# Two pairs of an up projection that multiply centred rows before the LayerNorm is finished

## The chip, the cores and the metric

The kernel runs as one program on all 8 cores of one Trainium2 chip, each core with its own slice of the sequence. Nothing is exchanged between the cores. The metric is device time in microseconds of the slowest core.

Each core has five engines with their own instruction streams, which wait for each other only by semaphores: TensorE (PE; its weight loads are listed apart as PEld), VectorE (DVE), ScalarE (ACT), GpSimd (POOL) and SyncE (SP), which here issues the weight DMAs. An fp32 matmul appears in the trace as two matmul records, so a pair of 16 matmuls has 32.

## The reference

One layer of an encoder trunk over 1024 tokens of width 1024: a token mixer, a cross-attention into 256 memory tokens, and a gated MLP with a causal convolution of three taps, each followed by `LayerNorm(alpha * x + h)`. The part that matters here is the end of the layer:

```python
def _layer_norm(x, g, b):
    mu = jnp.mean(x, axis=-1, keepdims=True)
    var = jnp.mean(jnp.square(x - mu), axis=-1, keepdims=True)
    return (x - mu) * lax.rsqrt(var + LN_EPS) * g + b

def _conv_ffn(x, w_up, conv_w, conv_b, w_down):
    a, g = jnp.split(x @ w_up, 2, axis=-1)
    a = causal_depthwise_conv(a, conv_w, width=3) + conv_b
    return (jax.nn.gelu(a) * g) @ w_down

x = _layer_norm(DN_ALPHA * x + _memory_cross_attention(x, ...), ln_g[l, 1], ln_b[l, 1])
x = _layer_norm(DN_ALPHA * x + _conv_ffn(x, ...), ln_g[l, 2], ln_b[l, 2])
```

`w_up` is 1024 by 5632 (2816 convolved columns and 2816 gate columns), `w_down` is 2816 by 1024, all fp32.

## The kernel before, in words

Each core owns 128 tokens and computes 130 (`OWN`): the two tokens ahead of its own feed the convolution (`HALO`). Activations lie with the 1024 features on partitions, as 8 tiles `[128, 130]`, so `rt`, `sq` and `xf` are `[128, 8, 130]`. On core 0 the two tokens ahead don't exist; `dve_ln_mask` multiplies their columns with 0 there and with 1 on the others (`DC[:, 6:7]`).

The order of work of each engine is written out by hand. Weights of all stages come in slots of 1 MB through 14 buffers of SBUF. SP issues the loads in slot order; each waits until the pair that last used its buffer is done. A *pair* is 256 output columns: two halves `f` of 128 columns, each a sum over 8 feature tiles in one PSUM bank. Stages around the change, in PE's order:

- `xo`, 4 pairs: the output projection of the cross-attention. DVE adds the residual into `rt` (L1808).
- The second LayerNorm (`lns[1]`). PE multiplies `rt` with a matrix of 1/1024, which leaves every token's mean on all partitions (L877). DVE subtracts it in two halves of four tiles (L898, semaphore `centred`). ACT squares each half (L939, `squared`). PE sums the squares in the same way (L887, `var`). DVE adds epsilon (L906), ACT takes the root (L945), DVE takes the reciprocal and refines it in four steps (L908 to L912), which gives `rstd` in `LNT`. DVE multiplies half 0 of `rt` with it and POOL half 1 (both L926). DVE applies weight and offset to the tiles of half 0 (L917), ACT to those of half 1 (L951), and DVE masks the two halo columns of each half (L960, semaphore `masked`).
- `up`, 22 pairs (L498): a pair's half 0 is a tile of 128 convolved columns, half 1 the tile of their gates. The first waits for `masked` 1 ahead of feature tile 0 and for `masked` 2 ahead of tile 4. Between pairs 1 and 2 PE turns `xf` for the last residual (`pe_turn_residual`, L1051), also behind `masked` 2; ACT copies that out (L1058). Behind each pair DVE makes the convolution from PSUM in three steps (L1872, L1874 twice), ACT the Gelu (L1418), and DVE multiplies with the gates in PSUM (L1879), which empties the bank. The pairs go round four banks, so pair `i` waits until pair `i - 4` is emptied.
- `down`, 4 pairs of 22 matmuls (L1068), then the last LayerNorm, by rows, and the store.

Of the kernel before, what the change touches and what calls it, by code (L numbers as in the profile page):

```python
# [21 lines left out]
ALU = mybir.AluOpType  # L22
ACT = mybir.ActivationFunctionType
# [3 lines left out]
P = 128  # L27
D = 1024
S = 1024
KD = D // P  # L30
# [4 lines left out]
QN = S // CORES  # L35
HALO = 2
OWN = QN + HALO
# [9 lines left out]
XH_HEADS = 4  # L47
# [44 lines left out]
PAIR_PIECE = {m: pcs for m, (_, _, pcs) in enumerate(PAIR_LIST)}  # L92
# [4 lines left out]
def ring_place(q):  # L97
    return q % RING


EXTRA_HOMES = ((7, PAIR0["cao"]), (8, PAIR0["km"] - 1), (9, PAIR0["km"] - 1), (10, PAIR0["km"] - 1), (11, PAIR0["km"] - 1),
               (12, PAIR0["vl"]), (13, PAIR0["xo"]))

# [139 lines left out]
def hybrid_layer(nc, xT, x_own, memT, w_slots, w_ff, b_ff, b_cols, su_bias, valid_u, valid_k, fox_halo_mask,  # L243
                 ca_mask, ca_halo_mask, halo_on, g_row, b_row, back_count, lam_re, lam_im, log_dt, b_re, b_im, c_re, c_im,
                 ssm_d, rel, rel_halo, conv, ln_cols, cum_scratch, out):
    with ExitStack() as ctx:
# [3 lines left out]
        def at(name, kb, cols, dt=F32):  # L250
            return nc.alloc_sbuf_tensor_at(name, [P, cols], dt, offset=base + int(kb * KB))
# [26 lines left out]
        CONV, LNC = at("CONV", 185.75, FF_TILES * 4), at("LNC", 186.125, 4 * KD)  # L278
        DC = at("DC", 186.375, 8)
        MX = at("MX", 186.5, 8)  # L280
# [40 lines left out]
        XF = at("XF", 44.5, KD * OWN)  # L321
        LNT = at("LNT", 49.5, 4 * OWN)
        HP = at("HP", 112.5, FF_TILES * QN)
        CV, GL = at("CV", 62, 2 * QN), at("GL", 63, 2 * QN)
        YT, XFT = at("YT", 149.5, D), at("XFT", 153.5, D)
        GROW, BROW = at("GROW", 157.5, D), at("BROW", 161.5, D)
# [8 lines left out]
        v3 = lambda t, k, n: t[:, :].rearrange("p (k n) -> p k n", k=k)  # L335
        v4 = lambda t, k, c, n: t[:, :].rearrange("p (k c n) -> p k c n", k=k, c=c)
        xh, xl = v3(XH, KD, NX), v3(XL, KD, NX)
        oxp, hp = v3(OXP, KD, OWN), v3(HP, FF_TILES, QN)
        gates, tg = v3(GATES, 24, OWN), v4(TG, 2, 2, OWN)
        uown, qf, qc, of, oc = (v3(t, PAIRS, OWN) for t in (UOWN, QF, QC, OF, OC))  # L340
        rt, sq, xf, qx, mgd, xres = (v3(t, KD, OWN) for t in (RT, SQ, XF, QX, MGD, XRES))
        ktf, ktc, vf, vc = v3(KTF, PAIRS, S), v3(KTC, PAIRS, CAK), v3(VF, 8, HALF), v3(VC, 6, HALF)
        pt = v4(PT, 2, 8, OWN)
        vt = v4(VT, ST, 2, VN)
        utok = v3(UTOK, NPB, HALF)
        pair_out = lambda m, w=OWN: bank(PAIR_BANK[m])[:, 0:2 * w].rearrange("p (f n) -> p f n", f=2)
# [11 lines left out]
        def raw_piece(q):  # L358

            return RAWS[HOME[q // 2]][:, q % 2 * PC:(q % 2 + 1) * PC]  # L360
# [9 lines left out]
        pair_done, pr_act, pr_dve = sem("pair_done"), sem("pair_emptied_by_act"), sem("pair_emptied_by_dve")  # L370
# [66 lines left out]
        def wait_banks(eng, m):  # L437

            if PAIR_BEFORE[m] is not None:
                eng.wait_ge(*emptied(PAIR_BEFORE[m]))  # L440

        def wait_loaded(pe, m):

            for n in sorted({q // 2 for q in PAIR_PIECE[m]}):
                pe.wait_ge(raw[HOME[n]], 16 * loads_before(n))
# [35 lines left out]
        def wait_pair(eng, m):  # L481

            eng.wait_ge(pair_done, m + 1)

        def pe_pair(pe, m, x, ready=None):


            dst = pair_out(m)
            nk = x.shape[1]
            wait_banks(pe, m)  # L490
            wait_loaded(pe, m)
            for f in range(2):
                for k in range(nk):
                    if ready and f == 0 and k % 4 == 0:
                        pe.wait_ge(*ready(k // 4))
                    w = raw_piece(PAIR_PIECE[m][k // 4])
                    c0 = k % 4 * 256 + f * P
                    mm = pe.matmul(dst[:, f, :], w[:, c0:c0 + P], x[:, k, :], start=(k == 0), stop=(k == nk - 1))  # L498
            mm.then_inc(pair_done, 1)


        def pe_su_bias(pe, j):

# [390 lines left out]
        def dve_ln_begin(dve, which, x, w):  # L894
            ln = lns[which]
            dve.wait_ge(ln["mean"], 1)
            for h in range(2):
                dve.tensor_tensor(x[:, halves_of(h), :], x[:, halves_of(h), :],  # L898
                                  bank(0)[:, 0:w].unsqueeze(1).to_broadcast([P, 4, w]),
                                  ALU.subtract).then_inc(ln["centred"], 1)  # L900

        def dve_ln_end(dve, which, x, y, w, chain):
            ln = lns[which]
            t = lambda j: LNT[:, j * OWN:j * OWN + w]
            dve.wait_ge(ln["var"], 1)
            dve.tensor_scalar(t(0), bank(1)[:, 0:w], EPS[which], None, ALU.add).then_inc(ln["veps"], 1)  # L906
            dve.wait_ge(ln["sqrt"], 1)
            chain(dve.reciprocal(t(2), t(1)))  # L908
            chain(dve.tensor_tensor(t(3), t(2), t(2), ALU.mult))
            chain(dve.tensor_tensor(t(3), t(3), t(0), ALU.mult))  # L910
            chain(dve.tensor_scalar(t(3), t(3), -0.5, 1.5, ALU.mult, ALU.add))
            dve.tensor_tensor(t(2), t(2), t(3), ALU.mult).then_inc(ln["rstd"], 1)  # L912
            dve.wait_ge(ln["rstd"], 1)
            ln_normalise(dve, which, x, w, 0).then_inc(ln["normed0"], 1)
            dve.wait_ge(ln["normed0"], 1)
            for k in range(4):
                sc = dve.tensor_scalar(y[:, k, :], x[:, k, :], ln_col(which, 0, k), ln_col(which, 1, k), ALU.mult,  # L917
                                       ALU.add)
            sc.then_inc(ln["scaled0"], 1)

        def ln_col(which, c, k):

            return LNC[:, (2 * which + c) * KD + k:(2 * which + c) * KD + k + 1]
# [10 lines left out]
        def act_ln_begin(act, which, x, x2, w):  # L934
            ln = lns[which]
            act.activation(WARM[:, :], DC[:, 5:6], ACT.Sqrt)
            for h in range(2):
                act.wait_ge(ln["centred"], h + 1)
                act.activation(x2[:, halves_of(h), :], x[:, halves_of(h), :], ACT.Square).then_inc(  # L939
                    ln["squared"], 1)  # L940

        def act_ln_sqrt(act, which, w):
            ln = lns[which]
            act.wait_ge(ln["veps"], 1)
            act.activation(LNT[:, OWN:OWN + w], LNT[:, 0:w], ACT.Sqrt).then_inc(ln["sqrt"], 1)  # L945
# [48 lines left out]
        def dve_x_normalise(dve, u):  # L994
            r = slice(0, P)
            dve.wait_ge(xa["exp"], u + 1)
            dve.reciprocal(x_col(r, 3, u), x_col(r, 2, u)).then_inc(xa["rsum"], 1)
            dve.wait_ge(xa["rsum"], u + 1)
            x = x_prob(u)[r, :]
            dve.tensor_scalar(x, x, x_col(r, 3, u), None, ALU.mult).then_inc(xa["p"], 1)  # L1000
# [38 lines left out]
        def act_x_values(act, h):  # L1039
            act.wait_ge(xa["pv"], h + 1)  # L1040
            act.activation(oxp[:, 2 * h:2 * h + 2, :], x_out(h), ACT.Copy).then_inc(xa["out"], 1)
# [222 lines left out]
        def _(act):  # L1264
# [139 lines left out]
            for u in range(XH_HEADS + 1):  # L1404
# [3 lines left out]
                if u == 2:  # L1408
                    after_pair(PAIR0["vl"])
            act_x_values(act, XH_HEADS - 1)  # L1410
            act_ln_begin(act, 1, rt, sq, OWN)
            act_ln_sqrt(act, 1, OWN)
            act_ln_scale(act, 1, rt, xf, OWN)
            for i, m in enumerate(STAGE_PAIRS["up"]):
# [10 lines left out]
        def _(pe):  # L1425
# [116 lines left out]
            for i, m in enumerate(STAGE_PAIRS["up"]):  # L1542
                if i == 2:
                    pe_turn_residual(pe)
                pe_pair(pe, m, xf, lambda i: (lns[1]["masked"], i + 1))
            for m in STAGE_PAIRS["down"]:
                pe_down(pe, m)

# [2 lines left out]
        def _(dve):  # L1551
# [8 lines left out]
            def chain(ins):  # L1560
                count["dv"] += 1
                ins.then_inc(dv, 1)
                dve.wait_ge(dv, count["dv"])
# [292 lines left out]
                dve_x_max(dve, u)  # L1856
            for u in range(XH_HEADS + 1):
                dve_x_normalise(dve, u)
            for m in STAGE_PAIRS["xo"]:
                after_pair(m)  # L1860
            dve_ln_begin(dve, 1, rt, OWN)
            dve_ln_end(dve, 1, rt, xf, OWN, chain)
            dve_ln_mask(dve)
            for i, m in enumerate(STAGE_PAIRS["up"]):
                ps = pair_out(m)
                cv = CV[:, i % 2 * QN:(i % 2 + 1) * QN]
                tap = lambda n: CONV[:, 4 * i + n:4 * i + n + 1]
                wait_pair(dve, m)
                for n in range(3):
                    x_ = ps[:, 0, 2 - n:2 - n + QN]  # L1870
                    if n == 0:
                        ins = TS(cv, x_, tap(2), tap(3), ALU.mult, ALU.add)  # L1872
                    else:
                        ins = STT(cv, x_, tap(2 - n), cv, ALU.mult, ALU.add)  # L1874
                    ins.then_inc(conv_step, 1 if n < 2 else 2)
                    if n < 2:
                        dve.wait_ge(conv_step, 4 * i + n + 1)
                dve.wait_ge(gelu_done, i + 1)
                TT(hp[:, i, :], GL[:, i % 2 * QN:(i % 2 + 1) * QN], ps[:, 1, HALO:OWN], ALU.mult).then_inc(pr_dve, 1)  # L1879
            for m in STAGE_PAIRS["down"]:  # L1880
                after_pair(m)
            dve_rows(dve, chain)
# [96 lines left out]
```

## Time and profile before

| What | Before |
|---|---|
| Time, median of 3 runs | 657.38 us (656.37 to 657.72) |
| The profiled execution's own time | 657.08 us |
| Its span on the slowest core (core 1) | 655.2 us |
| Spans of the 8 cores | 651.2 to 655.2 us |
| TensorE busy | 614.6 us, 94% of the span |
| VectorE busy | 302.7 us, 46% |
| ScalarE busy | 177.4 us, 27% |
| GpSimd busy | 96.0 us, 15% |
| DMA, mean over the span | 166 GB/s |

The span runs from the first to the last instruction of one core; the time of an execution holds in addition what lies around it. Busy shares are averages over stages with different limits. The trace says for each stretch of an engine's idle time which instruction released it, and it gives the chain of work that ended last, followed back from the last instruction. The granted clock is 1.00 where TensorE has its full 2.4 GHz and 0.50 where it has 1.2 GHz. All rows quoted below are of core 1.

### The profile page before, as it was taken

To read this page: it belongs to the slowest core of one execution; us is meant where nothing else is said; L and a number is where in the kernel's file an instruction comes from. 1 tells how busy PE (TensorE), PEld (TensorE's weight loads), DVE (VectorE), ACT (ScalarE), POOL (GpSimd) and SP (SyncE) were. 2 spreads that over 40 slices of the span, in tenths; PEclk is the share of its full clock that TensorE was granted. 3 is DMA by queue.
4 is the path that set the end of the run, shared out by engine and by line. 5 is a ranking of instruction groups with operands and counts; after the bars stand their busy time and mean duration, and the time that the engine had idled before them with its cause. 6 is when DMAs were issued, how large, how long until landed. Compare 5 with 4: busy or idle time off the path is not lost.

```text
span 655.2 us, 11576 instructions; the slowest of 8 cores (651.2 to 655.2 us)
## 1 busy us (share of the span) xinstructions
PE 614.6 (94%) x4851; PEld 568.1 (87%) x4851; DVE 302.7 (46%) x829; ACT 177.4 (27%) x359; POOL 96.0 (15%) x164
## 2 busy tenths in 40 slices
PE   3999999999999899999998998999999599999992
PEld 3899887899999899978897888999989499999882
DVE  2898971638555744134455365232430424343112
ACT  3727223212212100235444342413332210000101
POOL 3300000000342644303222220000100100000001
PEclk9999999999999999999999999999999989999997
DMA  7612121100131103799977547995549638896000
GB/s 211 220 66 69 66 72 59 55 12 2 65 98 66 68 11 124 180 321 324 353 277 231 173 152 232 332 357 217 200 185 276 238 141 305 288 297 257 1 0 32
DMA packets 19607, 108.53 MB, mean 166 GB/s; under 512 B 3346, under 2 KB 4914, under 8 KB 8420
## 3 DMA queue, kind: packets, MB, share of 16 engines
q1 hardware_dynamic: 15408, 97.01, 43.2%
q0 software_dynamic: 3568, 10.73, 5.8%
q8 instruction: 38, 0.62, 0.4%
q10 hardware_dynamic: 580, 0.06, 0.1%
q14 instruction: 13, 0.11, 0.1%
HBM read 107.23 MB, written 0.56 MB: 165 GB/s over the span
## 4 chain that ended last, share of the span: by engine, by line
PE 89%; DVE 6%; ACT 2%; DMA 1%; issue 1%; POOL 0%; POOLq 0%; SPq 0%; DVEq 0%
PE PS L498 30%; PE PS L558 15%; PE PS L566 12%; PE PS L1513 7%; PE PS L1068 6%; PE PS L525 4%; PE PS L758 2%; PE PS L744 2%; PE PS L629 1%; PE PS L640 1%; DVE SB L870 1%; PE PS L600 1%; PE PS L806 1%; DMA RAW<-in_w_slots 1%; PE PS L541 1%
## 5 line engine op out<-in xcount | busy, mean ns | idle before, releaser
L498 PE MATMUL PS<-XF,RAW 128*128 128x130 f32 x832 | 96.2, 279 | 6.0 <-DVE XF L960 6.0
L498 PEld LDWEIGHTS PS<-XF,RAW 128*128 128x128 f32 x832 | 95.8, 194 | 6.3 <-issue 6.3
L558 PE MATMUL PS<-WH,XH 128*128 128x256 f32 x280 | 81.7, 292 | 0.0
L558 PE MATMUL PS<-WL,XH 128*128 128x256 f32 x280 | 79.3, 283 | 0.0
L558 PE MATMUL PS<-WH,XL 128*128 128x256 f32 x280 | 79.2, 283 | 0.0
L498 PE MATMUL PS<-XRES,RAW 128*128 128x130 f32 x512 | 60.8, 278 | 0.0
L498 PEld LDWEIGHTS PS<-XRES,RAW 128*128 128x128 f32 x512 | 59.2, 193 | 1.2 <-issue 1.0
L558 PEld LDWEIGHTS PS<-WH,XH 128*128 128x128 f32 x280 | 53.5, 191 | 3.1 <-ACT VC L579 0.6
L558 PEld LDWEIGHTS PS<-WH,XL 128*128 128x128 f32 x280 | 53.5, 191 | 0.0
L558 PEld LDWEIGHTS PS<-WL,XH 128*128 128x128 f32 x280 | 53.5, 191 | 0.0
L566 PE MATMUL PS<-XH,WH 128*128 128x512 f32 (+1 forms) x128 | 46.9, 366 | 0.0
L566 PE MATMUL PS<-XH,WL 128*128 128x512 f32 (+1 forms) x128 | 46.0, 360 | 0.0
L566 PE MATMUL PS<-XL,WH 128*128 128x512 f32 (+1 forms) x128 | 46.0, 359 | 0.0
L1068 PE MATMUL PS<-RAW,HP 128*128 128x256 f32 x176 | 38.1, 379 | 0.0
L1068 PEld LDWEIGHTS PS<-RAW,HP 128*128 128x128 f32 x176 | 33.4, 190 | 4.5
L852 DVE CUSTOM_DVE_ANT_0 SB<-PS,MB 128x1024 f32<-128x1024 f32 (+1 forms) x16 | 16.4, 1025 | 36.4 <-PE PS L744 20.0
L691 POOL TENSOR_TENSOR YG<-T 128x130 f32<-128x130 f32 x16 | 8.2, 513 | 138.0 <-DVE T L656 138.0
L1872 DVE TENSOR_SCALAR CV<-PS,CONV 128x128 f32<-128x128 f32 x22 | 9.0, 410 | 41.5 <-PE PS L498 41.5
L478 DVE TENSOR_TENSOR WKL<-RAW,WKH 128x1024 fp32r<-128x1024 f32 x16 | 18.9, 1221 | 19.7 <-ACT WKH L471 19.7
L566 PEld LDWEIGHTS PS<-XH,WH 128*128 128x128 f32 x128 | 24.1, 188 | 3.7
L1418 ACT ACTIVATE GL<-CV 128x128 f32<-128x128 f32 x22 | 6.8, 310 | 74.5 <-DVE CV L1874 74.5
L566 PEld LDWEIGHTS PS<-XH,WL 128*128 128x128 f32 x128 | 24.1, 188 | 2.8
(352 smaller groups left out, 1173.3 us busy)
## 6 DMA issues: line engine op xcount, KB each, us to landing
RAW<-in_w_slots SPq DMA_DIRECT2D x87, 1024.0 KB, 6.7
XRAW<-in_xT SPq DMA_DIRECT2D x8, 513.0 KB, 8.1
MB<-cum_scratch POOLq DMA_DIRECT2D x8, 512.0 KB, 14.9
MB<-in_rel POOLq DMA_DIRECT2D x8, 320.0 KB, 5.3
RAW<-in_w_slots SPq DMA_DIRECT2D x8, 128.0 KB, 10.0
MRAW<-in_memT POOLq DMA_DIRECT2D x1, 1024.0 KB, 15.8
XRES<-in_x_own POOLq DMA_DIRECT2D x1, 520.0 KB, 4.6
GROW<-in_g_row POOLq DMA_DIRECT2D x1, 512.0 KB, 9.6
```

What stands on the lines that cost most here:

```text
L478: dve.tensor_tensor(WKL[HOME[n]][:, c], RAWS[HOME[n]][:, c], WKH[i % 2][:, c].bitcast(F32), ALU.subtract).then_inc(wk_lo, 1)
L498: mm = pe.matmul(dst[:, f, :], w[:, c0:c0 + P], x[:, k, :], start=(k == 0), stop=(k == nk - 1))
L525: pe.matmul(bank(block_bank(b))[:, 0:256], x_[:, k, P * b:P * b + P], w0_slice(w_, k), start=(k == 0 and x_ is xh and w_ is wh), stop=False)
L558: mm = pe.matmul(dst[:, 0:256], x_[:, k, p0:p0 + P], w_(q)[:, w], start=(k == 0 and x_ is xh and w_ is wh), stop=(k == KD - 1 and x_ is xl ...
L566: mm = pe.matmul(dst[:, 0:n], w_(q)[:, w], x_[:, k, p0:p0 + n], start=(k == 0 and i == 0), stop=(k == KD - 1 and i == 2))
L691: pool.tensor_tensor(YG[:, g:g + OWN], t4(0), t4(1), ALU.add).then_inc(yadd, 1)
L744: mm = pe.matmul(PS[:, c0:c0 + w], q[r, p, HALO:OWN], keys[r, p, k0 + c:k0 + c + w], start=True, stop=(kind != "fox" or not last))
L758: mm = pe.transpose(turn_bank(u, g)[:, i * P:(i + 1) * P], src[:, col:col + P], IDN[:, :])
L852: dve.tensor_tensor_reduce(prob_tile(u)[:, 0:n], PS[:, c0:c0 + n], bias, 1.0, LOWEST, ALU.add, ALU.max, MX[:, b:b + 1]).then_inc(s_sum, 1)
L1068: mm = pe.matmul(dst, hp[:, k, :], w[:, k % 4 * 256:(k % 4 + 1) * 256], start=(k == 0), stop=(k == FF_TILES - 1))
L1513: mm = pe.matmul(dst[:, f, :], a, b, start=(k == 0 and t == 0), stop=(k == KD - 1 and t == 2))
L1872: ins = TS(cv, x_, tap(2), tap(3), ALU.mult, ALU.add)
```

## The change

For the first two up pairs (`UNSCALED = 2`) the matmul takes another moving operand, `cg`: the centred rows times the LayerNorm weight, `[128, 8, 131]`. Its column 130 holds the LayerNorm offset, so that each output tile has a 131st column with the offset's product. Each output element then needs the token's `rstd` (a factor by column) and that 131st column (an addend by partition); they are put on when DVE empties the pair, on the convolved half ahead of the convolution and on the gates ahead of the last product. The halo mask goes on there too, as a row of ones and of the mask (`ONEM`). `xf` is made as before for pairs 2 to 21 and for the residual.

```diff
+UNSCALED = 2
+        CG, ONEM = at("CG", 35.5, KD * (OWN + 1)), at("ONEM", 61.25, OWN)
+        def pe_unscaled_pair(pe, m):
+            dst = pair_out(m, OWN + 1)
+            wait_banks(pe, m)
+            wait_loaded(pe, m)
+            for f in range(2):
+                for k in range(KD):
+                    if f == 0 and k % 4 == 0:
+                        pe.wait_ge(*((lns[1]["squared"] if k else lns[1]["centred"]), 3))
+                    w = raw_piece(PAIR_PIECE[m][k // 4])
+                    c0 = k % 4 * 256 + f * P
+                    mm = pe.matmul(dst[:, f, :], w[:, c0:c0 + P], cg[:, k, :], start=(k == 0), stop=(k == KD - 1))
+            mm.then_inc(pair_done, 1)
+        def dve_ln_gain(dve):
+            dve.wait_ge(lns[1]["centred"], 1)
+            for k in range(4):
+                cp = dve.tensor_scalar(cg[:, k, 0:OWN], rt[:, k, :], ln_col(1, 0, k), None, ALU.mult)
+            cp.then_inc(lns[1]["centred"], 1)
+        def act_ln_gain(act):
+            for k in range(4, KD):
+                cp = act.activation(cg[:, k, 0:OWN], rt[:, k, :], ACT.Copy, scale=ln_col(1, 0, k))
+            cp.then_inc(lns[1]["squared"], 1)
 # ScalarE
             act_x_values(act, XH_HEADS - 1)
+            act.wait_ge(xa["out"], XH_HEADS)
+            act.activation(cg[:, :, OWN], LNC[:, 3 * KD:4 * KD], ACT.Copy)
             act_ln_begin(act, 1, rt, sq, OWN)
+            act_ln_gain(act)
             act_ln_sqrt(act, 1, OWN)
 # TensorE
-                pe_pair(pe, m, xf, lambda i: (lns[1]["masked"], i + 1))
+                if i < UNSCALED:
+                    pe_unscaled_pair(pe, m)
+                else:
+                    pe_pair(pe, m, xf, lambda i: (lns[1]["masked"], i + 1))
 # VectorE
+            chain(dve.memset(ONEM[:, :], 1.0))
+            chain(TS(ONEM[:, 0:HALO], ONEM[:, 0:HALO], DC[:, 6:7], None, ALU.mult))
             for m in STAGE_PAIRS["xo"]:
                 after_pair(m)
             dve_ln_begin(dve, 1, rt, OWN)
+            dve_ln_gain(dve)
             dve_ln_end(dve, 1, rt, xf, OWN, chain)
...
+                row = ps[:, 0, :]
+                if i < UNSCALED:
+                    ps = pair_out(m, OWN + 1)
+                    row, gate = LNT[:, 0:OWN], LNT[:, (2 * i + 1) * OWN:(2 * i + 1) * OWN + QN]
+                    rstd = LNT[:, 2 * OWN:3 * OWN]
+                    shift = MX[:, 2 * i:2 * i + 2]
+                    dve.tensor_copy(shift.unsqueeze(2), ps[:, :, OWN:OWN + 1])
+                    TT(gate, ps[:, 1, HALO:OWN], rstd[:, HALO:OWN], ALU.mult)
+                    chain(TT(row, ps[:, 0, 0:OWN], rstd, ALU.mult))
+                    chain(STT(row, row, shift[:, 0:1], ONEM[:, :], ALU.add, ALU.mult))
                 for n in range(3):
-                    x_ = ps[:, 0, 2 - n:2 - n + QN]
+                    x_ = row[:, 2 - n:2 - n + QN]
...
-                TT(hp[:, i, :], GL[:, i % 2 * QN:(i % 2 + 1) * QN], ps[:, 1, HALO:OWN], ALU.mult).then_inc(pr_dve, 1)
+                if i < UNSCALED:
+                    STT(hp[:, i, :], gate, shift[:, 1:2], gl, ALU.add, ALU.mult).then_inc(pr_dve, 1)
+                else:
+                    TT(hp[:, i, :], gl, ps[:, 1, HALO:OWN], ALU.mult).then_inc(pr_dve, 1)
```

## Rows read from the trace of the kernel before

**Rows 1.** The page's first part: busy us (share of the span) and instructions of each engine.
```profile
PE 614.6 (94%) x4851; PEld 568.1 (87%) x4851; DVE 302.7 (46%) x829; ACT 177.4 (27%) x359; POOL 96.0 (15%) x164
```

**Rows 2.** The chain that ended last, in time: start us, us, engine and line.
```profile
515.01 2.07 PE PS L887 x16
...
523.05 9.91 PE PS L498 x64
532.96 0.87 PE PS L1051 x8
533.84 71.60 PE PS L498 x640
605.44 38.00 PE PS L1068 x176
```

**Rows 3.** Waits from 480 us on: who waited for whom, us in total, times, longest.
```profile
PE PS L498 <- DVE XF L960: 6.0, 1, 6.0
PE PS L887 <- ACT SQ L939: 1.5, 1, 1.5
PE PS L877 <- DVE RT L1808: 0.5, 1, 0.5
```

**Rows 4.** Busy us of each engine by stretch, granted clock, DMA share, GB/s.
```profile
513.60:515.00 1.40, 0.00 (x0) 0.00 (x0) 1.29 (x2) 0.68 (x2) 0.00 (x0) 1.00 1.03 322
515.00:517.10 2.10, 2.06 (x16) 1.86 (x16) 0.00 (x0) 0.56 (x1) 0.00 (x0) 1.00 0.97 402
520.00:523.00 3.00, 0.00 (x0) 0.00 (x0) 2.80 (x6) 1.19 (x4) 1.70 (x1) 0.74 0.00 0
524.00:526.00 2.00, 2.00 (x11) 2.00 (x10) 0.00 (x0) 0.77 (x1) 0.00 (x0) 0.50 0.00 0
605.00:643.00 38.00, 38.00 (x179) 33.51 (x179) 3.95 (x10) 1.79 (x3) 0.00 (x0) 1.00 0.00 0
```

**Rows 5.** Timelines of DVE, ACT, POOL: start us, us, engine line op [idle <-releaser].
```profile
513.59 1.30 DVE L898 TENSOR_TENSOR RT<-RT,PS 128x520 f32<-128x520 f32 x2 [2.15 <-PE PS L877]
514.32 1.24 ACT L939 ACTIVATE SQ<-RT 128x520 f32<-128x520 f32 x2 [16.47 <-DVE RT L898]
517.43 0.31 ACT L945 ACTIVATE LNT<-LNT 128x130 f32<-128x130 f32 x1 [1.87 <-DVE LNT L906]
520.08 1.70 POOL L926 TENSOR_TENSOR RT<-RT,LNT 128x520 f32<-128x520 f32 x1 [24.64 <-DVE LNT L912]
521.81 1.65 ACT L951 ACTIVATE XF<-RT,LNC 128x130 f32<-128x130 f32 x4 [4.07 <-POOL RT L926]
523.50 0.23 DVE L960 TENSOR_SCALAR XF<-XF,DC 128x8 f32<-128x8 f32 x1 [0.59 <-ACT XF L951]
529.42 0.41 DVE L1872 TENSOR_SCALAR CV<-PS,CONV 128x128 f32<-128x128 f32 x1 [5.69 <-PE PS L498]
531.06 0.29 DVE L1879 TENSOR_TENSOR HP<-GL,PS 128x128 f32<-128x128 f32 x1 [0.38 <-ACT GL L1418]
534.50 1.06 ACT L1058 ACTIVATE XFT<-PS 128x512 f32<-128x512 f32 x2
647.54 3.26 POOL L1111 TENSOR_TENSOR YT<-YT,BROW 128x256 f32<-128x256 f32 x4 [125.77 <-DVE YT L1096]
```

**Rows 6.** Durations by line: ns min/median/max, first and last start us.
```profile
L917 DVE TENSOR_SCALAR XF<-RT,LNC x8: 335/338/1120, 463.0 to 522.3; 128x130 f32<-128x130 f32 x8
L951 ACT ACTIVATE XF<-RT,LNC x8: 479/480/500, 464.1 to 523.0; 128x130 f32<-128x130 f32 x8
L1874 DVE SCALAR_TENSOR_TENSOR CV<-PS,CONV,CV x44: 350/351/353, 529.9 to 606.4; 128x128 f32<-128x128 f32 x44
L1792 DVE SCALAR_TENSOR_TENSOR GATES<-GATES,TG x8: 295/296/1644, 310.4 to 335.2; 128x130 f32<-128x130 f32 x8
```

**Rows 7.** SP's timeline: the first and last weight load behind an up pair.
```profile
529.41 0.33 SPq L1137 DMA_DIRECT2D RAW<-in_w_slots  x1
...
598.31 0.33 SPq L1137 DMA_DIRECT2D RAW<-in_w_slots  x1
```

More of the change, by code:

```diff
@@ L341, in hybrid_layer @@
         rt, sq, xf, qx, mgd, xres = (v3(t, KD, OWN) for t in (RT, SQ, XF, QX, MGD, XRES))
+        cg = v3(CG, KD, OWN + 1)
         ktf, ktc, vf, vc = v3(KTF, PAIRS, S), v3(KTC, PAIRS, CAK), v3(VF, 8, HALF), v3(VC, 6, HALF)
@@ L1878, in _ @@
                 dve.wait_ge(gelu_done, i + 1)
-                TT(hp[:, i, :], GL[:, i % 2 * QN:(i % 2 + 1) * QN], ps[:, 1, HALO:OWN], ALU.mult).then_inc(pr_dve, 1)
+                gl = GL[:, i % 2 * QN:(i % 2 + 1) * QN]
+                if i < UNSCALED:
+                    STT(hp[:, i, :], gate, shift[:, 1:2], gl, ALU.add, ALU.mult).then_inc(pr_dve, 1)
+                else:
+                    TT(hp[:, i, :], gl, ps[:, 1, HALO:OWN], ALU.mult).then_inc(pr_dve, 1)
             for m in STAGE_PAIRS["down"]:
```

## The prediction, made before the changed kernel ran

> **What bounds the kernel now.** I read the page's first part, then the chain in time, the waits, the stretches with their clock, and last the timelines around the second LayerNorm. TensorE is busy 94% of the span [rows 1]; the reader should see that an edit elsewhere can only pay by taking away time in which PE stands or runs slowly. Behind the LayerNorm PE never stands: on the chain the up pairs 2 to 21 are 71.60 us without a gap and the down pairs 38.00 us more [rows 2]. Its long stand from 480 us on is one: 6.0 us ahead of up pair 0, until the mask on `xf` [rows 3]. Two shorter ones lie ahead of it in the same LayerNorm, 0.5 us for the residual add and 1.5 us for the squares [rows 3].
>
> The stand costs twice. Pairs 0 and 1 have 64 matmul records and take 9.91 us; the 640 records after them take 71.60 us, that is 0.1119 each, and 64 at that pace are 7.16 us [rows 2]. The clock says why: it is granted in full while the squares are summed, also through the 1.40 us stretch ahead of it in which PE did nothing, falls during the long stand (0.74 in its last 3 us), and is 0.50 while PE is already at work again at 524 to 526 us [rows 4]. So the stretch from the end of the squares' sum (515.01 + 2.07 = 517.08) to the start of pair 2 (533.84) takes 16.76 us, of which 7.16 for two pairs and 0.87 for the turning [rows 2] are work at the full clock.
>
> **The change part by part.**
>
> *PE's stand before pair 0.* Pair 0 now needs `cg` and no longer `xf`. DVE makes tiles 0 to 3 of it behind its centring, which ends at 513.59 + 1.30 = 514.89 [rows 5]. The nearest row, the tile-wise weight and offset in L917, has 0.34 us each [rows 6]: four take 1.35 us and end at 516.25. ACT makes tiles 4 to 7 behind its squares, which end at 514.32 + 1.24 = 515.56; the nearest row, L951, has four in 1.65 us [rows 5], so they end at 517.2. PE is free at 517.08. It wants tile 0 then and tile 4 after 8 records (0.90 us), at 517.98. Both are there, so the 5.97 us go to nothing, and PE works without a pause from 515.01 on.
>
> From the other side: if DVE's four took L917's dearest value, 1.12 us [rows 6], they would end at 519.4, and PE would stand 2.3 us. That value fell while POOL worked at its half of the rows; POOL has no work here before 520.08 [rows 5], so I take 0.34. If ACT's four did not overlap at all, 0.48 each [rows 6], they would end at 517.5, still ahead of 517.98. Neither can end before the centring, so no gain lies on that side beyond the 5.97 us.
>
> *The LayerNorm's own tail* (L906 to the second mask) goes on beside the two pairs. It starts with the squares' sum, which is no later. DVE's four new instructions lie ahead of L906 in its order and are done at 516.25, ahead of 517.08. ACT's four lie ahead of the root (L945, 517.43) and are done at 517.2; the unoverlapped 517.5 would put the root off by under 0.1 us. So the second mask still ends at 523.50 + 0.23 = 523.73 [rows 5].
>
> *The clock.* PE's longest stand here is now the 1.5 us before the squares' sum, through which the clock held [rows 3, 4]. So I take the full clock for pairs 0 and 1: 7.16 us. The 131st column: by the down matmuls (38.00 us for 176 records of 256 columns, 0.216 each) against 0.1119 for 130 columns [rows 2], a column costs 0.83 ns, and 64 records cost 0.05 us more. Together 7.21 us: pair 0 ends at 520.7, pair 1 at 524.29.
>
> At the same place a rule of the skill speaks against the change. The rows show 130-column outputs at 0.1119 us a record, and there both halves of a bank begin at an even word [rows 2]. The Trainium skill (Advanced Engine Details and Errata, PSUM Cachelines) says that PSUM is written in lines of two fp32 values and that a pattern which does not keep two consecutive elements together slows a matmul significantly. With 131 columns the second half of each pair begins at an odd word. The output is still one run of consecutive words, so I read the rule as not applying; by the rows the sum is 0.05 us, by the rule 32 records are slower, which is a rival below.
>
> *The turning of `xf`* waits for the second mask, 523.73, and PE comes to it at 524.29: 0.56 us of room, no wait. It takes 0.87 us, and pair 2 starts at 525.16 instead of 533.84.
>
> *The eviction of pairs 0 and 1.* It stands behind the second mask in DVE's order, so pair 0, done at 520.7, is first touched at 523.73. Before, a pair took 1.93 us (529.42 to 531.06 + 0.29 [rows 5]). Four instructions are new: the copy of the two addends (0.23, as the mask on 8 columns [rows 5]), two products with `rstd` (0.29 each, as L1879 [rows 5]), addend and mask (0.35, as L1874 [rows 6]); the last product becomes 0.35 instead of 0.29. With the waits between them that is 1.2 us more, 3.1 us a pair. Pair 0 is emptied at 526.9 and pair 1 at 530.0. Who waits: PE's pair 4 wants pair 0's bank at 525.16 + 2 x 3.58 = 532.3 (32 records of 0.1119 are 3.58 us), pair 5 wants pair 1's at 535.9. More than 5 us of room for each, and DVE, at 1.93 of every 3.58 us from then on, has caught up by pair 3. ACT's first two Gelus move with this, and behind them its copy of the turned residual (534.50, 1.06 us [rows 5]), which nothing before the down stage wants. Price: nothing. Were the cover gone, it would be 2.5 us for both.
>
> *What lies before.* ACT's copy of the offset column with its wait for the last cross-attention output, and DVE's two instructions for `ONEM`, are issued while PE runs the xo pairs. ACT then waits 16.47 us ahead of its first square [rows 5]; the Sqrt table that is called for ahead of the squares has that room too. Nothing.
>
> *DMA and SP's queue.* No load is moved in SP's order, but each waits for a pair, and pair 0 is done 8.7 us earlier. The first such load was issued at 529.41 and the last at 598.31 [rows 7]; between 520 and 523 us the DMA engines were idle with every buffer full [rows 4]. So 14 slots lie ahead of PE at the start, and from pair 2 on loads and pairs keep the distance that they had. In the down stage nothing is loaded at all (DMA share 0.00 [rows 4]). Nothing to pay.
>
> *The sum.* 16.76 - 7.21 - 0.87 = 8.68 us earlier for pair 2 and all behind it; 5.97 of it is the stand and 2.70 the clock. What is late next in this stage is the 0.5 and 1.5 us stands, which stay. The profiled execution took 657.08 us: 657.08 - 8.68 = 648.40. The median of the runs is 0.30 us above that execution, which would give 648.70. I forecast 648.5.
>
> **The rivals.**
>
> *A: the LayerNorm's tail ends last.* The turning waits as soon as the second mask is over 0.56 us later than 523.73. If DVE's new four cost 1.12 us each, PE and the tail are 2.3 us late and the time is 650.7. For it: they stand ahead of L906 on an engine that the whole tail goes through. Against it: POOL is idle there [rows 5].
>
> *B: records with an odd output start are slower.* Twice the duration for the 32 records of the second halves would be 3.6 us, 652.0; for all 64 it would be 7.2 us, 655.6. For it: no row shows an odd start. Against it: the words are consecutive. This is what the rule on PSUM lines above would give.
>
> *C: the clock falls all the same,* from the stands of 0.5 and 1.5 us together. Pairs 0 and 1 then keep their 9.91 us: 651.1. Against it: it was 1.00 to the end of the squares' sum [rows 4].
>
> *D: the change does not do what it says,* and pair 0 still waits for the tail, by an order on an engine that I overlooked: 657.1, no change. Against it: its two waits are served by instructions that stand ahead of L906 and L945.
>
> *E, slower:* the evictions. VectorE instructions of this size have taken 1.12 and 1.64 us instead of 0.3 [rows 6]. If all 16 of pairs 0 and 1 took 1.64 us, DVE would need 27 us with the two Gelus and empty pair 1 at 550.7; pair 5 would start 14.8 us late, and the time is 663.2. The point from which the change loses is 544.6, that is 20.9 us for both evictions, against 6.2. Against it: POOL works neither then nor until 647.54 [rows 5].
>
> **How the numbers follow.** Forecast 0.79, A 0.06, B 0.06, C 0.04, D 0.02, E 0.03. What a measurement of this kernel can tell from no change is about 0.2%, 1.3 us. All of the forecast, A, B and C are faster by more: 0.95; D is the same: 0.02; E is slower: 0.03. The forecast's own spread is that of the runs (656.37 - 8.68 = 647.7 for the lowest), a little more below for the cores. Upward the range reaches over A and C, to 651.2; B, D and E stay out, 0.11. So 647.4 to 651.2.
>
> **What would show it.** Right: in the chain in time the squares' sum is followed by 64 records of some 7.2 us with no DVE or POOL piece between, then the turning, and the clock is 1.00 throughout. The wait of up pair 0 for `xf` is gone, the turning waits under 0.1 us, and the first weight load behind an up pair is issued within 4 us of the squares' sum. The two first evictions take some 3.1 us and no later pair waits for a bank. Wrong: a clock of 0.50 in pairs 0 and 1 (C), records there of clearly over 0.113 us at the full clock (B), a wait of PE for `cg` or for the mask (A), or a wait of pair 4 or 5 for DVE (E).

## The result: 648.76 us, and where the 8.6 us went

The changed kernel takes 648.76 us (median of 4 runs, 648.22 to 649.58) against 657.33 us before (4 runs): a ratio of 0.9875, 95% interval 0.9859 to 0.9890. The forecast was 648.5 us. (In some executions of most kernels here, the one before included, two or more cores ran some 3% longer or more; times and ratios below are of the other executions.)

The profiled execution took 649.58 us, span 647.8 us on core 2. TensorE's share hardly moves: that is how a removed stand looks on an engine that is busy 94% of the time [rows 1].

```profile
PE 612.5 (95%) x4851; PEld 565.7 (87%) x4851; DVE 303.0 (47%) x843; ACT 178.5 (28%) x364; POOL 95.9 (15%) x164
```

The chain that ended last, in time (start us, us, engine and line; line numbers of the changed kernel: L894 sums the means, L904 the squares, L516 is the unscaled pairs, L1081 the turning, L501 the other up pairs, L1098 the down pairs):

```profile
512.79 2.07 PE PS L894 x16
...
516.30 2.06 PE PS L904 x16
518.36 7.20 PE PS L516 x64
525.55 0.87 PE PS L1081 x8
526.43 71.60 PE PS L501 x640
598.03 38.00 PE PS L1098 x176
```

Against [rows 2]: there 5.97 us of DVE and ACT lay between the squares' sum and the first pair, here the pair follows at once. From the squares' sum to the end of the down stage the chain is now PE alone. The waits of PE from 480 us on in this LayerNorm, against [rows 3], hold only the two short stands:

```profile
PE PS L904 <- ACT SQ L963: 1.5, 1, 1.5
PE PS L894 <- DVE RT L1844: 0.5, 1, 0.5
```

And the clock, against [rows 4] (busy us of PE, PEld, DVE, ACT, POOL, then granted clock, DMA share, GB/s): 1.00 from the last residual add to the end of the down stage, where it had been 0.74 and 0.50 in between.

```profile
516.30:518.40 2.10, 2.10 (x18) 2.10 (x19) 0.68 (x5) 1.73 (x5) 0.00 (x0) 1.00 1.00 409
521.00:524.00 3.00, 3.00 (x29) 3.00 (x28) 2.90 (x7) 0.89 (x3) 1.71 (x1) 1.00 0.40 145
524.00:526.00 2.00, 2.00 (x20) 2.00 (x20) 1.33 (x7) 1.98 (x3) 0.00 (x0) 1.00 0.92 389
```

The new work, from the timelines of DVE, ACT and SP, against [rows 5, 7]:

```profile
516.10 0.88 DVE L942 TENSOR_SCALAR CG<-RT,LNC 128x130 f32<-128x130 f32 x4
516.76 1.27 ACT L969 ACTIVATE CG<-RT,LNC 128x130 f32<-128x130 f32 x4
521.99 0.33 SPq L1167 DMA_DIRECT2D RAW<-in_w_slots  x1
524.80 0.23 DVE L990 TENSOR_SCALAR XF<-XF,DC 128x8 f32<-128x8 f32 x1 [0.59 <-ACT XF L981]
524.94 0.15 DVE L1914 COPY MX<-PS 128x2 f32<-128x2 f32 x1
527.48 0.35 DVE L1930 SCALAR_TENSOR_TENSOR HP<-LNT,MX,GL 128x128 f32<-128x128 f32 x1 [0.38 <-ACT GL L1451]
```

DVE has its four tiles of `cg` at 516.98 and ACT at 518.03; PE wants them at 518.36 and 0.9 us later. The second mask ends at 525.03, and PE comes to the turning at 525.55. The first eviction takes 2.89 us, from 524.94 to 527.83.

One measure serves all runs below: **the stage**, from the start of DVE's last residual add (the end of the xo stage) to the start of up pair 2. The add, before (core 1) and after (core 2):

```profile
511.01 0.43 DVE L1808 SCALAR_TENSOR_TENSOR RT<-XF,PS 128x260 f32<-128x260 f32 x1 [3.15 <-PE PS L498]
512.30 0.42 DVE L1844 SCALAR_TENSOR_TENSOR RT<-XF,PS 128x260 f32<-128x260 f32 x1 [3.15 <-PE PS L501]
```

Before, the stage takes 22.83 us on core 1 (511.01 to 533.84) and 22.62 to 23.09 us on the eight cores. After, it takes 14.13 us on all eight, within 0.01 us: 8.70 us less on core 1, and 8.50 to 8.97 us over the eight. The spread is that of the kernel before: its clock goes back to 1.00 between 16.8 and 17.8 us into the stage, core by core. What follows it is 121.4 us in both, on every core. The spans of the two profiled executions differ by 7.4 us, since core 2 of the later one reached the stage 1.29 us later than core 1 of the earlier one (512.30 against 511.01).

### The profile page after: what moved, and what is told of

Its sections match the earlier page's. It is cut to its first block, busy times and chain, and to the rows that moved or that the text cites. A ratio compares the mean times of both kernels' runs of the same rounds, so it can differ in the third digit from the quotient of the medians.

```text
span 647.8 us, 11596 instructions; the slowest of 8 cores (642.5 to 647.8 us)
## 1 busy us (share of the span) xinstructions
PE 612.5 (95%) x4851; PEld 565.7 (87%) x4851; DVE 303.0 (47%) x843; ACT 178.5 (28%) x364; POOL 95.9 (15%) x164
## 4 chain that ended last, share of the span: by engine, by line
PE 90%; DVE 6%; ACT 1%; DMA 1%; issue 1%; POOL 0%; POOLq 0%; SPq 0%; DVEq 0%
PE PS L501 29%; PE PS L575 15%; PE PS L583 12%; PE PS L1546 7%; PE PS L1098 6%; PE PS L542 4%; PE PS L775 2%; PE PS L761 2%; PE PS L646 1%; PE PS L657 1%; DVE SB L887 1%; DMA RAW<-in_w_slots 1%; PE PS L617 1%; PE PS L823 1%; PE PS L516 1%; PE PS L558 1%
## 5 line engine op out<-in xcount | busy, mean ns | idle before, releaser
L501 PE MATMUL PS<-XF,RAW 128*128 128x130 f32 x768 | 86.3, 275 | 0.0
L501 PEld LDWEIGHTS PS<-XF,RAW 128*128 128x128 f32 x768 | 86.1, 190 | 0.2 <-issue 0.2
L501 PE MATMUL PS<-XRES,RAW 128*128 128x130 f32 x512 | 61.3, 279 | 0.0
L501 PEld LDWEIGHTS PS<-XRES,RAW 128*128 128x128 f32 x512 | 59.7, 194 | 1.2 <-issue 1.0
L1098 PE MATMUL PS<-RAW,HP 128*128 128x256 f32 x176 | 38.1, 379 | 0.0
L1098 PEld LDWEIGHTS PS<-RAW,HP 128*128 128x128 f32 x176 | 33.4, 190 | 4.5
L583 PEld LDWEIGHTS PS<-XL,WH 128*128 128x128 f32 x128 | 24.1, 188 | 2.7
```

The lines of the kernel that those rows point to most:

```text
L583: mm = pe.matmul(dst[:, 0:n], w_(q)[:, w], x_[:, k, p0:p0 + n], start=(k == 0 and i == 0), stop=(k == KD - 1 and i == 2))
L1098: mm = pe.matmul(dst, hp[:, k, :], w[:, k % 4 * 256:(k % 4 + 1) * 256], start=(k == 0), stop=(k == FF_TILES - 1))
```

## The experiments

**The wait put back.** All the new work stays; only what pairs 0 and 1 wait for is as before.

```diff
-                        pe.wait_ge(*((lns[1]["squared"] if k else lns[1]["centred"]), 3))
+                        pe.wait_ge(lns[1]["masked"], k // 4 + 1)
```

> The changed kernel with all its new work, but pairs 0 and 1 wait for the masks on xf as before. Theory (all of the gain comes from PE not waiting, and the new work on DVE and ACT lies beside other work): the stand of 6.0 us and the slow clock come back, 657.4 us, the time of the kernel before. Rival (the new evictions lie on the path and the gain was only net of them): 2.4 us more than before, 659.8 us.

Measured: ratio to the kernel before 1.0005 (0.9990 to 1.0021); four runs from 655.99 to 658.17 us. Its chain in time has the stand (516.15 to 522.12) and the slow pairs again:

```profile
514.08 2.07 PE PS L904 x16
...
522.12 9.83 PE PS L516 x64
531.95 0.87 PE PS L1081 x8
532.82 71.60 PE PS L501 x640
```

The stage takes 22.74 us on that core (core 3), within the 22.62 to 23.09 us of the kernel before. So the 14 DVE and 5 ACT instructions that the change adds cost nothing that these runs can tell, and the gain is in what PE waits for.

**The stand filled.** The kernel before, with matmuls for nothing in the stand.

```diff
             pe_ln(pe, 1, rt, sq, OWN, emptied(PAIR0["xo"] + 3))
+            for k in range(24):
+                pe.matmul(bank(2)[:, 0:OWN], ONES[:, :], sq[:, k % KD, :], start=True, stop=True)
```

> The kernel before, with 24 matmuls (48 records, 5.4 us) whose result is not used, put into PE's stand ahead of up pair 0; the waits stay. Theory: pair 0 starts no earlier, but the clock doesn't fall, pairs 0 and 1 take 7.2 instead of 9.9 us, and the time is 657.3 - 2.7 = 654.6 us. Rival (the two pairs are slow for another reason than the clock, such as what is done beside them): no change, 657.3 us.

Measured: 654.90 us (five runs from 654.19 to 655.52), ratio 0.9965 (0.9951 to 0.9980). PE's timeline (L1543 is the filling, L498 the up pairs):

```profile
515.45 2.06 PE L887 MATMUL PS<-SQ,ONES 128*128 128x130 f32 x16 [1.46 <-ACT SQ L939]
517.34 5.53 PE L1543 MATMUL PS<-SQ,ONES 128*128 128x130 f32 x48
523.49 7.40 PE L498 MATMUL PS<-XF,RAW 128*128 128x130 f32 x64 [0.62 <-DVE XF L960]
```

Pair 0 starts no earlier behind the squares' sum than before, yet the two pairs take 7.40 us instead of 9.91 [rows 2], and the clock is 1.00 throughout. The stage is 20.31 us on all eight cores, 2.52 us shorter than before on core 1 (2.31 to 2.78 over the eight). This is the clock's part by itself; the other 6.18 us of the 8.70 are the stand and starting up after it, since 64 records take 7.20 us where PE comes to them without a stand and 7.40 us behind one.

**One unscaled pair instead of two.** `UNSCALED = 1`.

> Only pair 0 takes the centred rows; pair 1 waits for xf as in the kernel before. Theory (the gain is the stand of 5.97 us plus 2.70 us of clock): pair 0 ends 3.6 us after the squares' sum, the first mask comes 5.97 us after it, so PE stands 2.4 us ahead of pair 1 and the time is 648.8 + 2.4 = 651.1 us; the clock stays at 1.00, since in the kernel before it was still 1.00 that long into the stand. Rival: any stand behind the LayerNorm that PE is not spared lets the clock fall as before; then 2.7 us more, 653.8 us.

Measured: three runs of 651.75, 651.95 and 653.59 us, ratio 0.9930 (0.9909 to 0.9952). Neither theory holds as it was written. PE stands 2.37 or 2.38 us as forecast, and five cores keep the clock; their stage is 16.72 or 16.73 us. On cores 1, 2 and 5 it falls, and theirs is 18.37 us. Core 2, the end of the stand, then by stretch:

```profile
524.07 3.24 PE L501 MATMUL PS<-XF,RAW 128*128 128x130 f32 x19 [2.38 <-DVE XF L990]
522.00:524.00 2.00, 0.00 (x0) 0.00 (x0) 1.89 (x5) 1.17 (x3) 0.80 (x1) 1.00 0.61 152
524.00:526.00 2.00, 1.93 (x14) 1.96 (x15) 1.39 (x6) 1.77 (x3) 0.00 (x0) 0.84 0.94 340
526.00:528.00 2.00, 2.00 (x12) 2.00 (x11) 1.06 (x3) 0.31 (x1) 0.00 (x0) 0.50 0.12 49
528.00:530.00 2.00, 2.00 (x16) 2.00 (x16) 0.41 (x1) 0.00 (x0) 0.00 (x0) 0.80 0.00 0
```

The clock is still 1.00 while PE stands and falls when PE is back at work. The theory had read off the kernel before only that the clock is 1.00 at that point of a stand; what follows a stand that ends there, no row had shown. On core 4, where the stand lies at 517.8 to 520.2 us, it never falls:

```profile
518.00:520.00 2.00, 0.00 (x0) 0.00 (x0) 1.96 (x5) 1.07 (x3) 0.89 (x1) 1.00 0.75 164
520.00:522.00 2.00, 1.84 (x16) 1.87 (x17) 1.33 (x7) 1.86 (x3) 0.00 (x0) 1.00 1.00 336
522.00:524.00 2.00, 2.00 (x20) 2.00 (x19) 1.13 (x4) 0.31 (x1) 0.00 (x0) 1.00 0.28 115
```

The same kernel again, on another chip:

> The kernel with one unscaled pair once more, for a second look at the clock behind its stand of 2.4 us: in the first look it fell on cores 1, 2 and 5 and stayed at 1.00 on the five others. If the fall hangs on the core or on the work that it had, the same three cores fall again; if it hangs on when the stand lies, others do. A core that keeps its clock needs 16.7 us from the last residual add to pair 2, one that loses it 18.4 us.

Measured: 651.74 us, one run. The clock fell on core 6 alone (18.38 us), and cores 1, 2 and 5 kept it with the rest (16.72 or 16.73 us). Core 6:

```profile
524.00:526.00 2.00, 2.00 (x12) 2.00 (x11) 1.20 (x4) 0.31 (x1) 0.00 (x0) 0.50 0.05 12
```

So it is not the work that a core has, and all 16 had the same stand. Since the chip was another one, these two traces alone don't exclude the single core as the cause; the last section has traces that do. The Trainium skill (TensorE: Matmul & The Clock Gate, What's actually happening) says that the watch over the activity runs freely and isn't started by the kernel, so that the same program meets it at different points. The two traces agree with that, and what sets the point on a core was not tried.

**A later tail.** Five more instructions in the refinement of `rstd`, in this LayerNorm only (`which` is 1).

```diff
+            for n in range(5 if which else 0):
+                chain(dve.tensor_tensor(t(3), t(2), t(2), ALU.mult))
             chain(dve.tensor_tensor(t(3), t(2), t(2), ALU.mult))
```

> The changed kernel with five more instructions of 0.32 us in DVE's refinement of rstd, so that the second mask comes 1.6 us later. Theory (the turning of xf waits for that mask, with some 0.5 us of room): PE waits 1.1 us there, 649.9 us, and the clock holds. Rival (the tail has far more room than that): 648.8 us, no change against the changed kernel.

Measured: two runs, 649.00 and 649.55 us, too few for an interval, so the trace has to tell. The stage is 15.51 us on all eight cores, 1.38 us longer:

```profile
516.76 7.37 PE L516 MATMUL PS<-CG,RAW 128*128 128x131 f32 x64
518.63 1.61 DVE L927 TENSOR_TENSOR LNT<-LNT 128x130 f32<-128x130 f32 x5
525.00 0.23 DVE L992 TENSOR_SCALAR XF<-XF,DC 128x8 f32<-128x8 f32 x1 [0.59 <-ACT XF L983]
525.28 1.10 PE L1083 MATMUL PS<-IDN,XF 128*128 128x128 f32 x8 [1.16 <-DVE XF L992]
```

The tail is 1.64 us later; 0.5 us of it is room, 1.16 us is PE's stand, and the turning takes 0.22 us more behind a stand. The room is as small as forecast: the next 0.5 us in this tail are free, the ones after are not.

**Longer evictions.** Six more products in each of the first two.

```diff
                     chain(STT(row, row, shift[:, 0:1], ONEM[:, :], ALU.add, ALU.mult))
+                    for n in range(6):
+                        chain(TT(row, row, ONEM[:, :], ALU.mult))
```

> The changed kernel with six more products with the row of ones and mask in each of the first two evictions, 0.33 us each: 2.0 us more a pair, 4 us in all (the result differs on no core but the first, where the mask is only applied again). Theory (pair 4 and pair 5 have over 5 us of room behind these evictions): no change, 648.8 us. Rival (the evictions are near the path): PE waits for a bank ahead of pair 4 or 5, up to 4 us, 652.8 us.

Measured: 648.02 us (four runs from 646.59 to 648.56), ratio 0.9863 (0.9850 to 0.9876), beside 0.9871 (0.9856 to 0.9885) for the changed kernel on the same chip:

> The changed kernel itself, beside the next three on the same chip: 648.8 us.

That one measured 648.21 us (three runs from 647.43 to 649.30), and both have a stage of 14.12 to 14.13 us on all cores. DVE was 1.95 us longer on each:

```profile
524.87 1.94 DVE L1919 TENSOR_TENSOR LNT<-LNT,ONEM 128x130 f32<-128x130 f32 x6
528.41 0.35 DVE L1932 SCALAR_TENSOR_TENSOR HP<-LNT,MX,GL 128x128 f32<-128x128 f32 x1 [0.38 <-ACT GL L1451]
533.21 0.35 DVE L1932 SCALAR_TENSOR_TENSOR HP<-LNT,MX,GL 128x128 f32<-128x128 f32 x1 [0.38 <-ACT GL L1451]
```

An eviction took 1.93 us before and 2.89 us with the change, which adds 0.96 us; three times that is hidden just as well.

**The two short stands.** Sums of the means for tiles 0 to 5 ahead of the last residual add:

```diff
-            pe_ln(pe, 1, rt, sq, OWN, emptied(PAIR0["xo"] + 3))
+            pe.wait_ge(*emptied(PAIR0["xo"] + 2))
+            for k in range(KD):
+                if k == 6:
+                    pe.wait_ge(*emptied(PAIR0["xo"] + 3))
+                mm = pe.matmul(bank(0)[:, 0:OWN], ONES[:, :], rt[:, k, :], start=(k == 0), stop=(k == KD - 1))
+            mm.then_inc(lns[1]["mean"], 1)
+            pe_variance(pe, 1, sq, OWN)
```

> The changed kernel; PE sums the means of tiles 0 to 5 already while DVE adds the residual into tiles 6 and 7. Theory (the two short stands of PE in this LayerNorm are what is left, 0.5 and 1.5 us): the first of them goes, 648.8 - 0.5 = 648.3 us. Rival (that stand is needed elsewhere, so that a wait later takes its place): 648.8 us.

Measured: 647.40 us (646.95 to 647.91), ratio 0.9857 (0.9844 to 0.9870). That interval overlaps the changed kernel's on the same chip (0.9856 to 0.9885), so here the stage has to tell (below). Then, on top, centring, squaring and the squares' sum in parts of two tiles:

```diff
-            for h in range(2):
+            for h, ks in enumerate(parts_of(which)):
                 act.wait_ge(ln["centred"], h + 1)
-                act.activation(x2[:, halves_of(h), :], x[:, halves_of(h), :], ACT.Square).then_inc(
-                    ln["squared"], 1)
+                act.activation(x2[:, ks, :], x[:, ks, :], ACT.Square).then_inc(ln["squared"], 1)
...
```

> As the one before, and centring and squaring go in four parts of two tiles instead of two parts of four. Theory: the first square is ready after 0.9 instead of 1.4 us, and ACT's parts of some 0.4 us keep up with PE's 0.45 us a part, so another 0.5 us goes: 647.8 us. Rival (a fixed cost for each instruction eats it, PE waits between the parts): 648.3 us or more.

Measured: 646.61 us (five runs from 644.72 to 647.08), ratio 0.9837 (0.9824 to 0.9850), wholly below that of the changed kernel on the same chip. Its chain in time:

```profile
511.03 1.80 PE PS L1579 x16
512.86 0.44 DVE RT L917
513.32 0.43 ACT SQ L965
513.79 2.06 PE PS L906 x16
515.85 7.19 PE PS L516 x64
```

The stages of the two kernels are 13.33 to 13.35 us and 12.85 to 12.86 us on all cores: 0.79 us less than after the change, and 0.49 us less again. Of the first, 0.5 us is the stand that is gone, as expected; with it goes the restart behind it, 0.27 us, which the expectation did not have (the sum takes 1.80 us behind xo's last matmul instead of 2.07). This version is the fastest of the study.

## Why the prediction was right

- *The sum.* Forecast 8.68 us for the stage, measured 8.70 us on core 1, from which the sum was read, and 8.50 to 8.97 us over the eight. That the sum meets core 1 is its merit; that core 1 lies near the middle of the eight is luck, since the clock's part differs by core. The split was a little off: the clock 2.70 us forecast, 2.52 measured; the stand 5.97 forecast, 6.18 with the restart. The prediction had put the restart of 0.2 us on the clock, because it compared the slow pairs with records that follow each other without a stand.
- *`cg` in time.* Right. Both terms were set too high: DVE's four take 0.88 us, not 1.35, since each lasts 0.28 us and the next starts after 0.20, where the prediction added up whole durations; ACT's take 1.27, not 1.65.
- *The clock holds through stands of 0.5 and 1.5 us.* Right on all eight cores of both traces of the changed kernel. Rival C did not come. How near it was, the rows quoted did not tell: elsewhere in the traces, core 1 of the kernel before among them, the clock falls behind a stand of 1.65 us (last section). That 1.5 us is short enough was read from this one place, and its chance of 0.04 rested on that alone.
- *The 131st column.* 64 records take 7.20 us, as forecast (7.21). Rival B did not come: second halves that begin at an odd word cost nothing that shows, so the rule of the Trainium skill (Advanced Engine Details and Errata, PSUM Cachelines) on elements that don't lie together did not bear here on a consecutive output with an odd start.
- *The turning with 0.56 us of room.* 0.52 us measured: the second mask ends 12.72 us into the stage, as before. The later tail shows that this is where rival A would have begun.
- *The evictions.* 2.89 us instead of 3.1; the first ends at 527.83, and pair 4 starts two pairs of 3.58 us behind 526.43, at 533.6. Rival E did not come: none of the 16 instructions took over 0.36 us, with POOL idle beside them.
- *DMA.* Nothing: behind the stage all cores take 121.4 us, before and after, though every load behind a pair is issued earlier.

The range's lower side was set by the runs' scatter, and that scatter is enough to account for what is left, the difference between 648.5 and 648.76: it comes from ahead of the stage, which the cores reach at 507 to 512 us. Part of it is the clock again. Over the eleven traces of this case (88 core executions), the cores whose clock fell behind neither of two earlier stands reach the stage at 506.1 to 508.1 us, those whose clock fell behind both at 508.2 to 512.3 us.

## What to carry to other kernels

Where the engine that bounds the kernel waits for a normalisation, let it multiply what is ready and put the factor by token and the offset on at the eviction; enough of such work is needed to cover the whole tail, not a part of it, since a remaining stand of 2.4 us lengthened the stage by 2.6 to 4.2 us. Price a stand of TensorE with what it does to the clock behind it, and measure the stage in the trace: where the clock holds, it repeats to 0.02 us here, while whole runs scatter by 1 to 2.4 us.

## What the runs showed of the hardware that was not expected

A stand of 2.37 us brought the clock to 0.50 on 4 of 16 core executions (one core in one traced execution) and left it at 1.00 on 12, with the same program; a fall cost 1.65 us, and it came after TensorE had taken up work again. Two stands far ahead of the change, in the code that all eleven traces share, do the same: behind one of 1.65 us, at about 226 us, the clock fell on 60 of the 88 core executions, and around one of 2.56 us, at about 356 us, on 71. The first of them on cores 2 and 3 of the changed kernel (the end of the stand, then a later stretch with its clock):

```profile
227.64 0.60 PE L657 MATMUL PS<-HH,CT 128*32 128x130 f32 x4 [1.65 <-DVE UOWN L697]
229.60:231.60 2.00, 2.00 (x12) 2.00 (x11) 1.97 (x8) 0.00 (x0) 1.02 (x2) 0.52 0.00 0
224.24 0.61 PE L657 MATMUL PS<-HH,CT 128*32 128x130 f32 x4 [1.65 <-DVE UOWN L697]
226.20:228.20 2.00, 2.00 (x19) 2.00 (x18) 1.97 (x8) 0.00 (x0) 1.02 (x2) 1.00 0.00 0
```

It is not the single core either: core 0 of the chip on which the kernel with one unscaled pair first ran lost the clock behind that stand in the traces of the wait put back, the stand filled and the later tail, and kept it in that of one unscaled pair. Stands of 1.16 and 1.46 us in this LayerNorm brought it down in no trace, and neither did one of 2.20 us at about 405 us, while that of 5.97 us did so on all eight cores in both traces that have it. So the length alone does not decide, since 1.65 us cost the clock more often than 2.20 and 2.37 us; what does was not tried. TensorE's records behind a stand of 0.5 us and more take 0.2 to 0.3 us longer in all than those that follow without one.
